# One selection store in place of four, and the compressed values in the middle of a filling

### What is the reference?

```python
imp = jnp.einsum('bghsn,nj->bgsj', p_cmp, agg)        # importance of each of 32 blocks of 64 keys
imp = jnp.where(jnp.asarray(forced), FORCED_SCORE, imp)
imp = jnp.where(jnp.asarray(causal), imp, -1.0)
_, idx = lax.top_k(imp, min(SEL_TOP_N, n_slc))        # the 8 blocks that a query may look at
...
s = jnp.einsum('bqghd,bgqnkd->bgqhnk', qc, kg) * SCALE
p = masked_softmax(s, mask).astype(vg.dtype)          # over the keys of the chosen blocks alone
```

### Which lines change?

1. The four store DMAs of a selection become one. `sel` in DRAM now has the shape 2 x 32 x 128 (parity, block, query), and the one DMA writes it from all 128 partitions of `selbT`. The semaphore counts follow (16 for a store in place of 64).
2. So that DRAM still holds the even blocks first and the odd ones behind them, line 960 writes its bits with the two halves apart (`"p (two k) -> p k two"`). The two DMAs that read `sel` back take the same bytes in the same order as before.
3. Where an item has compressed values, its filling is cut in two halves by matmul count (`filling_cut`), and `c0` comes between them, not ahead of them; `c1` stays behind the filling.

```diff
+        def filling_cut(u, j):
+            first, second = [], []
+            left = sum(hi - lo for i, lo, hi in filling(u, j)) // 2
+            for i, lo, hi in filling(u, j):
+                mid = min(hi, lo + left)
+                left -= mid - lo
+                first += [(i, lo, mid)] * (mid > lo)
+                second += [(i, mid, hi)] * (hi > mid)
+            return first, second
...
                 if cmp_values_at(u, j):
+                    ahead, behind = filling_cut(u, j)
+                    fill(ahead)
                     cmp_values(u + 1, "c0", (0, 1, 2))
-                fill(u, j)
-                if cmp_values_at(u, j):
+                    fill(behind)
                     cmp_values(u + 1, "c1", (3,))
+                else:
+                    fill(filling(u, j))
...
-                    dve.scalar_tensor_tensor(out=selb[:], in0=imp[:, 2, :], scalar=top8[:, 7:8], in1=passing[:, qt, :],
+                    dve.scalar_tensor_tensor(out=selb[:].rearrange("p (two k) -> p k two", two=2),
+                                             in0=imp[:, 2, :].rearrange("p (k two) -> p k two", two=2),
+                                             scalar=top8[:, 7:8],
+                                             in1=passing[:, qt, :].rearrange("p (k two) -> p k two", two=2),
                                              op0=ALU.is_ge, op1=ALU.mult).then_inc(s_cch, 1)
...
-                for b in range(4):
-                    sp.dma_start(out=seld[par].rearrange("two (k b q) -> b k two q", b=4, q=32)[b],
-                                 in_=selbT[32 * b:32 * b + 32, :]).then_inc(d_sel, 16)
-                sp.wait_ge(d_sel, 64 * (n + 1))
+                sp.dma_start(out=seld[par].rearrange("j (b q) -> b j q", b=4), in_=selbT[:]).then_inc(d_sel, 16)
+                sp.wait_ge(d_sel, 16 * (n + 1))
```

More of the change, by code:

```diff
@@ L195, in build_program @@
     fgd = dt_in("fg", [128, D])
-    seld = nc.dram_tensor("sel", [2, 2, 16 * 128], BF16, kind="Internal").ap()
+    seld = nc.dram_tensor("sel", [2, 32, 128], BF16, kind="Internal").ap()
     outd = nc.dram_tensor("out", [OWN, D], F32, kind="ExternalOutput").ap()
@@ L538, in pe_program, with fill @@
                 feature_chunk(i, own_cols if chunks[i].seg == "q" else all_cols)
-            def fill(u, j):
-                for i, lo, hi in filling(u, j):
+            def fill(pieces):
+                for i, lo, hi in pieces:
                     seg = chunks[i].seg
@@ L959, in chain_step @@
                     dve.wait_ge(s_cch, b + 8)
-                    dve.scalar_tensor_tensor(out=selb[:], in0=imp[:, 2, :], scalar=top8[:, 7:8], in1=passing[:, qt, :],
+                    dve.scalar_tensor_tensor(out=selb[:].rearrange("p (two k) -> p k two", two=2),
+                                             in0=imp[:, 2, :].rearrange("p (k two) -> p k two", two=2),
+                                             scalar=top8[:, 7:8],
+                                             in1=passing[:, qt, :].rearrange("p (k two) -> p k two", two=2),
                                              op0=ALU.is_ge, op1=ALU.mult).then_inc(s_cch, 1)
                     if u != chosen[0]:
-                        dve.wait_ge(d_sel, 64 * chosen.index(u))
+                        dve.wait_ge(d_sel, 16 * chosen.index(u))
                     dve.wait_ge(s_cch, b + 9)
@@ L1282, in kept @@
                 sp.wait_ge(s_cch, chain0[u] + 10)
-                for b in range(4):
-                    sp.dma_start(out=seld[par].rearrange("two (k b q) -> b k two q", b=4, q=32)[b],
-                                 in_=selbT[32 * b:32 * b + 32, :]).then_inc(d_sel, 16)
-                sp.wait_ge(d_sel, 64 * (n + 1))
+                sp.dma_start(out=seld[par].rearrange("j (b q) -> b j q", b=4), in_=selbT[:]).then_inc(d_sel, 16)
+                sp.wait_ge(d_sel, 16 * (n + 1))
                 for two in range(2):
+                    rows = seld[par, 16 * two:16 * two + tiles, :].rearrange("k q -> (k q)").unsqueeze(0)
                     sp.dma_start(out=keep[64 * two:64 * two + 64, par, 0:tiles, :].rearrange("p k q -> p (k q)"),
-                                 in_=seld[par, two:two + 1, 0:tiles * 128].to_broadcast([64, tiles * 128])).then_inc(d_keep[par], 16)
+                                 in_=rows.to_broadcast([64, tiles * 128])).then_inc(d_keep[par], 16)
             for u in range(32):
```

### Where does the old version spend its time?

How to read it: one execution, slowest core, us unless ns; L and a number is a source line. 1 busy time by engine, 2 the same in 40 slices (tenths; PEclk the granted TensorE clock), 3 DMA queues, 4 the chain that set the end, 5 groups by cost and what they waited for, 6 DMA issues and landing times.

```text
span 1857.5 us, 33106 instructions; the slowest of 8 cores (1849.2 to 1857.5 us)
## 1 busy us (share of the span) xinstructions
PE 1833.0 (99%) x12098; PEld 1065.6 (57%) x12098; DVE 623.3 (34%) x1625; ACT 565.8 (30%) x941; POOL 191.1 (10%) x332
## 2 busy tenths in 40 slices
PE   8999999999999999999999999999999999999998
PEld 6845475675675675654455555555444444444787
DVE  3720024554554556651113333123111111101235
ACT  6711126656656654642120011110111000111013
POOL 0001012112112111110000000000000000000100
PEclk9999999999999999999999999999999999999999
DMA  9936333223223213345434434434434434344944
GB/s 294 284 69 90 63 49 68 50 43 70 47 44 70 58 33 66 75 87 101 80 69 83 77 69 79 81 68 79 81 68 84 75 69 89 70 72 103 247 101 159
DMA packets 75212, 165.53 MB, mean 89 GB/s; under 512 B 37552, under 2 KB 41136, under 8 KB 71088
## 3 DMA queue, kind: packets, MB, share of 16 engines
q0 software_dynamic: 31456, 105.35, 32.7%
q1 hardware_dynamic: 43456, 57.67, 10.8%
q10 hardware_dynamic: 144, 0.39, 0.1%
HBM read 253.85 MB, written 8.59 MB: 141 GB/s over the span
## 4 chain that ended last, share of the span: by engine, by line
PE 94%; DMA 3%; DVE 1%; SPq 1%; issue 1%; ACT 0%; DVEq 0%; ACTq 0%
PE psum L409 94%; DMA sb_KV<-wpan 1%; DMA sel<-sb_selbT 1%; DMA sb_keep<-sel 0%; PE psum L420 0%; SPq L1284 0%; DVE sb_KV L1066 0%; SPq L1232 0%; ACT sb_pT L765 0%; DVE sb_hT L1130 0%; ACT sb_ex L751 0%; DVE sb_oc L1004 0%; ACT sb_pan L668 0%; SPq L1238 0%; DVE sb_hT L1140 0%
## 5 line engine op out<-in xcount | busy, mean ns | idle before, releaser
L409 PE MATMUL psum<-sb_hT,sb_pan 128*128 128x512 bf16 (+5 forms) x4288 | 877.8, 354 | 5.2 <-DVE sb_KV L1030 3.4
L409 PEld LDWEIGHTS psum<-sb_hT,sb_pan 128*128 128x128 bf16 x4288 | 410.2, 98 | 382.5 <-issue 7.4
L409 PE MATMUL psum<-sb_hT,sb_KV 128*128 128x512 bf16 (+4 forms) x2176 | 408.3, 348 | 0.0
L409 PEld LDWEIGHTS psum<-sb_hT,sb_KV 128*128 128x128 bf16 x2176 | 207.3, 98 | 195.1
L409 PE MATMUL psum<-sb_R,sb_KV 128*128 128x512 bf16 (+1 forms) x1328 | 319.0, 348 | 0.0
L679 ACT ACTIVATE sb_KV<-psum,sb_cA 128x512 f32<-128x512 f32 (+2 forms) x144 | 92.4, 641 | 688.8 <-PE psum L409 688.5
L765 ACT ACTIVATE sb_pT<-psum 128x512 bf16<-128x512 f32 x392 | 234.1, 597 | 206.5 <-PE psum L409 204.0
L409 PE MATMUL psum<-sb_KV,sb_pT 128*128 128x129 bf16 x1728 | 169.1, 221 | 2.6 <-DVE sb_pT L1020 2.4
L409 PEld LDWEIGHTS psum<-sb_KV,sb_pT 128*128 128x128 bf16 x1728 | 132.0, 98 | 67.8 <-issue 5.7
L1118 DVE TENSOR_TENSOR sb_KV<-psum,sb_KV 128x512 f32<-128x512 f32 x64 | 44.3, 692 | 372.3 <-PE psum L409 372.3
L409 PEld LDWEIGHTS psum<-sb_R,sb_KV 128*128 128x128 bf16 x1328 | 129.9, 98 | 66.6
(11 more groups left out here) (109 smaller groups left out, 987.4 us busy)
## 6 DMA issues: line engine op xcount, KB each, us to landing
sb_pan<-wpan POOLq DMA_DIRECT2D x120, 512.0 KB, 7.2
sb_KV<-wpan POOLq DMA_DIRECT2D x74, 512.0 KB, 7.1
sb_R<-xctx SPq DMA_DIRECT2D x8, 1024.0 KB, 10.4
sb_KV<-xctx SPq DMA_DIRECT2D x8, 1024.0 KB, 11.9
sb_hT<-xctx SPq DMA_DIRECT2D x8, 1024.0 KB, 21.9
out<-sb_hT SPq DMA_DIRECT2D x14, 512.0 KB, 3.0
sb_hT<-wpan SPq DMA_DIRECT2D x6, 1024.0 KB, 17.3
sb_R<-wpan POOLq DMA_DIRECT2D x6, 512.0 KB, 32.1
```

The source lines that it names most:

```text
L409: return pe.matmul(out, lhsT=lhsT, rhs=rhs, start=start, stop=stop, skip_group_check=True)
```

### What were the times without the change?

| | us |
|---|---|
| median of 3 runs | 1858.73 (1856.78 to 1859.6) |
| the profiled execution | 1859.0 |
| its longest core, first to last instruction (core 5) | 1857.5 |
| its other cores | 1849.2 to 1856.0 |
| PE busy on core 5 | 1833.0 (99%) |

### What did the forecast say?

PE was taken as the bound, busy 1833.0 of 1857.5 us on core 5. 1857.5 - 2.4 - 1.9 - 1.7 + 0.2 = 1851.7; core 6's floor 1851.8, plus 1.5, less 0.3, gave 1853.0, range 1850.5 to 1858.5.

### Did it help?

The kernel needs nearly the same time, 0.19% less.

| | before | changed |
|---|---|---|
| median of 12 runs each, one chip, us | 1856.58 | 1852.95 |
| lowest and highest compared | 1854.75 to 1859.6 | 1852.44 to 1853.93 |
| ratio | | 0.9981, 95% interval 0.9973 to 0.999 |
| the profiled execution, us | 1859.0 | 1853.93 |

The medians are over all 12 runs; two on each side in which a whole die was slowed down are left out of the ratio, and without them the medians are 1856.19 and 1852.86. The changed kernel is faster by 0.19%, and the time forecast, 1853.0, is the one measured. The gain is not: 5.7 us were forecast, 3.3 to 3.6 came. Two of the three runs of the kernel before that stand ahead of the prediction are the slowest of the ten compared, and the profiled one, on which the sum was made, is near the upper edge of their range.

A forecast was written before the change was run, and what follows sets the result against it.

The forecast's parts named there:

- The last group: First selecting unit there: PE's stall for line 1030 falls from 3.4 to 1.5 us, and 1.7 us of lowered clock goes.
- The crowded store: The single store beside a weight load at the last group lands in 7 us, bounds 5.5 and 11.6.
- All four mask waits, 2.4 us, go: PE's four waits for the mask of line 1020 on core 5 vanish, a gain of 2.4 us.
- the reads' landing: At group 0's first selecting unit, the second read of keep takes 8 us, mostly beside the load; keep there at 295.9.
- No mask wait over 0.6 us on any core: Expected profile sign: DVE's mask waits at most 0.6 us for keep at the four first selecting units, on every core.
- The slowest core: Cannot be below core 6: 1852.1 less about 0.3 of lines 1020 and 1030, so 1851.8 us.
- `c0` (+0.2): Moving c0 into the filling's middle only shifts the stall; 0.2 us lost in sum, bounds -2.1 and +1.2.
- The base: The sum starts at core 5's span, 1857.5 us; the profiled execution is taken as 0.3 above the median.
- The load takes it back: Rival: the last group's store still lands only when the load is through, about 708.7; time 1857 us, chance 0.22.
- Few engines for many pieces: Rival: the single store starts with 4 engines, not 16, and lands 5.8 us later when crowded; 1863 us, chance 0.08.
- No gain: Rival: another core shows a stall of its own in other runs; 1858 to 1860 us, chance 0.08.

The follow-up runs named there:

- e6: The changed kernel with the selection of unit 26 (the last group's first selecting unit) stored a second time behind the first; 1858.65 us.
- e0: The changed kernel run once more, with nothing changed, as yardstick for the others; 1853.04 us.
- e4: The changed kernel with POOL's next weight load held for 8 items behind the compressed values of each group's first selecting unit; 1852.39 us.
- e2: The kernel before, four stores and their written bits kept, with only c0 moved to the middle of the filling; 1858.35 us.
- e10: The same kernel as e2 (four stores, c0 in the middle of the filling), repeated on another chip; 1858.02 us.
- e7: The kernel before's four stores, c0 in the middle of the filling, and POOL's weight load held for 8 items as in e4; 1853.5 us.
- e9: The kernel before (four stores, c0 ahead of the filling) with only POOL's weight load held for 8 items as in e4; 1852.64 us.

### Why the prediction came out as it did

1. **The last group (1.9 us at PE, 1.7 of clock): right, step by step.** The crowded store took 7.0 us on core 6 (5.3 to 7.4 over the cores) where 7 was taken; the stall went to 1.5, the clock to 1.00. e6 brings both terms back, with the same sizes. The clock's term is of core 5 of that one run: cores that stood as long lost nothing or twice as much elsewhere (last section).
2. **"All four mask waits, 2.4 us, go": wrong, and the step that failed is the reads' landing.** The four were not what the step took them for: on core 5 only 1.52 and 0.33 stood at a first mask of groups 0 to 2, and 0.35 and 0.22 stood at the last group, where they went with the late `keep`. The store did land at 2.1 us, under the 2.5 taken. But for the second read 8 us was taken beside the load, from a median of 3.3 and a worst of 11.6; it took 11.1. The 11.6 was the row to take: of the 48 reads only two had been issued close behind a load, at 797.84 (loads at 796.34 and 797.40), and their landings were 9.4 and 11.6 us, almost those of core 6 now. The mask at group 0 starts 11.6 to 13.9 us behind the store's issue, where the forecast had `keep` at 11.1, and where the cores of the kernel before lay at 12.0 to 14.8: on five cores (0, 3, 4, 6 and 7) it is even later than it was (core 7: 13.9 for 12.4). So it stands 0.96 to 3.27 us there, and PE 0.2 to 1.3 us in all on six cores. An earlier issue had moved the reads into the load; in the kernel before they were issued over 6 us behind it and took 2.6 to 4.1 us at this place. "No mask wait over 0.6 us on any core" missed with it.
3. **The slowest core: near.** 1851.8 was forecast, 1852.4 is core 6 of the profile. PE's waits of point 2 there, 1.3 us, are more than the 0.6.
4. **`c0` (+0.2): right in its mechanism.** The stall only changed its place: 1.74 us from score to score before and after. Its sum over 31 items is the same to 0.1 us, since the small loss in the long items and the gain at the first `c0` cancel. What it costs when `c0` is later still follows from the same three numbers (0.50, 0.57, 0.14), to 0.02 us in a short item. Not foreseen: with four stores beside a load the move makes the kernel about 2 us slower, by a later `keep` at the last group.
5. **The base: not what was taken.** The sum goes from core 5's 1857.5, and "the profiled execution is 0.3 above the median" of three runs. The median of twelve is 1856.58, so the profiled execution lay 2.4 above it. The level after came out because the sum ended at a floor that core 6 and 7 showed, and not at the difference. That it came out to 0.05 us is luck: the waits of point 2 made the profiled run 0.6 slower than the 1853.3 forecast for it, and that run lies 1.0 above its median where 0.3 was taken off.
6. **The rivals.** "The load takes it back" wanted the store through with the load at about 708.7, a time of 1857; the reads were issued at 704.8 on core 6, 7.2 us behind the load's issue, where core 5 needed 9.7. For groups 0 to 2 it was half true, by way of the reads. "Few engines for many pieces": the count is there, the cost isn't. The second queue's packets fell from 43456 to 42016, by 1440. By the Trainium skill ("DMA: Bandwidth & Descriptors", Why a DMA increments its semaphore by 16 and not by 1) each engine that takes part posts one write to the semaphore. For 96 stores on 16 engines in place of 24 on 4 that makes 1536 - 96 = 1440 fewer, so the trace agrees with its 4 engines. But the landing beside the load was at most 7.4 us, below the 10 from which that rival decides. "No gain" is ruled out by the interval, 0.9973 to 0.999.

### What carries over to other kernels?

A small store with its read back, on which an engine waits, is priced by what else the DMA engines move in that time more than by its own count: four stores took 3.7 us in a quiet stretch and one took 2.0, and both fitted into the slack. Here four stores away from a load were as good as one beside it, and moving the load was the cheaper edit. If a step is made earlier, look at which transfer it now runs into. And before a sum is made on one profiled execution, compare its cores with each other: a core that stands only in some runs is scatter, and its loss is the maximum over eight draws.

### What did the runs show of the hardware that wasn't expected?

**The cores of a pair don't fare alike.** In 26 runs of the kernel before, beside e0 to e4, in all 104 pairs, one core of the pair is over 1.5 us longer than the other, now the even one, now the odd one (medians 1852.8 and 1849.3). With a single store it is 17 pairs of 40 (e0), with the load held 6 of 44 (e4). The profiles show where it arises. Time from the first store's issue to the reads' issue at the last group, and when POOL issued the load, by each core's own clock:

| | the core that comes first | its partner |
|---|---|---|
| before | 7.8 to 8.0 us, load at 695.5 to 695.9 | 8.8 to 9.7, load at 698.0 to 699.0 |
| e2 and e10, four stores | 7.9 to 8.1 | 8.8 to 9.7 |
| changed and e0, one store | 5.1 to 5.9 | 6.7 to 7.4 |
| e7 and e9, no load beside | 3.65 to 3.70 | 3.65 to 3.70 |

In every pair of the runs with a load beside, the core that comes later (by 0.4 to 3.2 us) has the later landing, and the difference disappears when the loads do. That both cores' loads meet at something the pair shares is the reading that fits; nothing here shows what it is, nor whether the two spans start at the same moment, so "later" holds for each core's own clock alone. It explains the two rows that the prediction could only set side by side, core 7's mask that did not wait and core 5's that did.

**A DVE delay of about 2 us costs a core about 2 to 5.5 us, by what the clock does.** The standing is alike: PE's wait for the chunk goes from 1.5 to 3.4 or 3.5, with 0.2 of a wait for the mask on many of these cores. The clock behind it is not. On core 1 of e6 it is 0.79 over 8 us, 1.7 us lost. On core 4 of e2 it is 0.76 over 14 us, 3.4 lost, which is how that core came to 1858.0. And core 0 of e10, with a mask wait of 2.30, kept its clock:

```profile
720.41 0.38 PE L420 MATMUL psum<-sb_hT,sb_pan 128*128 128x512 bf16 x1 [3.39 <-DVE sb_KV L1044]
```
```profile
716.00:730.00 14.00, 10.58 (x77) 5.93 (x75) 12.46 (x37) 6.19 (x11) 3.84 (x6) 1.00 0.57 103
```

Its span is 1853.3, that of the other three cores that stood so 1854.3 to 1855.9. A shorter stall can cost the clock too. In the kernel before, core 1's mask stood 0.42 us and its PE 1.90, and the granted clock stayed at 1.00 from 716 to 730; core 4's mask stood 0.61, its PE 2.09, and its clock was 0.79 from 716 to 724:

```profile
716.00:724.00 8.00, 6.61 (x35) 3.62 (x36) 6.80 (x22) 2.42 (x5) 1.86 (x5) 0.79 0.78 138
```

So the length of the stall doesn't settle by itself what the clock does. Over all twelve profiles, none of the 81 cores whose longest wait of PE at this place was 1.90 us or less lost any clock behind it, and of the 15 that stood longer 14 did.

**The rewritten line 974 costs DVE more than line 960 did**: 0.36 us for 0.25, the same 32 elements a partition in another order. Over 24 units this is 2.6 us of DVE; PE's time from score to score and its wait for the chunk show none of it.
